# Gathering the tokens of the later expert jobs with an indirect DMA and TensorE transposes instead of one-hot matmuls

### Which function is being tuned?

```python
D_MODEL = 1024; SEQ = 256; N_EXPERTS = 8; TOP_K = 2; D_EXPERT = 3584

def swiglu(h, wg, wu, wd):
    return jnp.einsum('bnf,fd->bnd', jax.nn.silu(jnp.einsum('bnd,df->bnf', h, wg)) * jnp.einsum('bnd,df->bnf', h, wu), wd)

def moe_swiglu(h, router, wg, wu, wd):
    logits = jnp.einsum('bnd,de->bne', h, router).astype(jnp.float32)
    top_v, top_i = lax.top_k(logits, TOP_K)
    probs = jax.nn.softmax(top_v, axis=-1)
    gates = jnp.sum(jax.nn.one_hot(top_i, N_EXPERTS, dtype=jnp.float32) * probs[..., None], axis=-2).astype(h.dtype)
    y = jnp.zeros_like(h)
    for e in range(N_EXPERTS):
        y = y + gates[..., e:e + 1] * swiglu(h, wg[e], wu[e], wd[e])
    return y
...
        hx2 = rms_norm(x, ffn_pre[l]) * (1.0 + sc2) + sh2
        x = x + g2 * rms_norm(channel_mixer(hx2, l, *ffn_params), ffn_post[l])
```

### What does the change do?

- After the first job's gather, GpSimd adds the high and low parts of the tokens back together (`h2_rows`) and stores them to DRAM as 256 rows and one row of zeros.
- In each job, TensorE makes two matmuls of one column after B8 (`index_slots`), which give the token number of each slot less 256; VectorE adds 256, clamps it at zero and converts it to an integer in two small operations, and GpSimd starts an indirect DMA that fetches the 128 rows of 4 KB into `xt`. There are always 11 such transfers; those left over when the loop ends are started behind it with small VectorE copies, and the kernel ends only when all have landed.
- After B13 the job turns step 12, then makes eight transposes of `xt` into the banks (`turn_gathered`), then turns step 13, which stood behind D11 before. ScalarE copies the banks to `xg_hi`, and VectorE subtracts that from the banks for `xg_lo`.
- The 32 one-hot matmuls of a job are gone. ScalarE and VectorE split step 12 ahead of the weights of the unit that follows B13, and step 13 once D11 has been used.

```diff
+        index_f = moe("index_f", [P, 8], F32)
+        index = moe("index", [P, 8], U32)
...
+        h2_rows = place("h2_rows", [P, 2, D], F32, mo[0])
...
+        xt = moe("xt", [P, D], F32)
...
             eng.wait_ge(sem("stored"), 64)
+            eng.wait_ge(sem("tokens_in"), 16 * JOBS)
...
+            def turn_gathered(j):
+
+                eng.wait_ge(sem("tokens_in"), 16 * j + 16)
+                for half in range(2):
+                    for k in range(4):
+                        ins = eng.transpose(mi[2 + half][:, k * P:(k + 1) * P],
+                                            xt[:, (4 * half + k) * P:(4 * half + k + 1) * P], ident[:])
+                    ins.then_inc(sem("gathered"), 1)
+
+            def index_slots():
+
+                for t in range(2):
+                    ins = eng.matmul(mi[3][:, 0:1], one_hot[:, t, :].bitcast(F32), token_of[:, t:t + 1],
+                                     start=(t == 0), stop=(t == 1))
+                ins.then_inc(sem("indexed"), 1)
...
                     if kind == "D":
-                        if st == STEPS - 2:
-
-                            for half in range(2):
-                                eng.wait_ge(sem("xg_hi_done"), 2 * j + 3 + half)
-                                gather(h2_lo, half)
-                            turn(STEPS - 1)
                         down(n, st)
...
+                    if (kind, st) == ("B", 8):
+                        eng.wait_ge(sem("one_hot_ready"), j + 2)
+                        index_slots()
                     if (kind, st) == ("B", STEPS - 1):
 
                         eng.wait_ge(sem("scat_set"), j + 2)
-                        eng.wait_ge(sem("one_hot_ready"), j + 2)
-                        for half in range(2):
-                            gather(h2_hi, half)
+                        turn_gathered(j)
+                        turn(STEPS - 1)
...
+                    if (kind, st) == ("B", STEPS - 1):
+                        turned_hi(st - 1)
                     if (kind, st) == ("D", STEPS - 3):
+                        eng.wait_ge(unit_used, HALVES + j * JU + n + 1)
                         turned_hi(STEPS - 1)
...
-                    if kind == "B" and st >= 1:
+                    if kind == "B" and 1 <= st < STEPS - 1:
                         turned_hi(st - 1)
                     if (kind, st) == ("B", STEPS - 1):
-                        gathered_hi(j + 1)
+                        gathered_hi(2 * j + 4)
...
+                    if (kind, st) == ("B", STEPS - 1):
+                        turned_lo(st - 1)
                     if (kind, st) == ("D", STEPS - 3):
-                        gathered_lo(j + 1)
                         turned_lo(STEPS - 1)
+                        for half in range(2):
+                            x = (slice(None), slice(4 * half, 4 * half + 4), slice(None))
+                            eng.wait_ge(sem("xg_hi_done"), 2 * j + half + 3)
+                            tt(xg_lo[x].rearrange("p k n -> p (k n)"), mi[2 + half][:],
+                               xg_hi[x].rearrange("p k n -> p (k n)"), ALU.subtract).then_inc(sem("xg_cut"), 1)
...
+                    if (kind, st) == ("B", 9):
+                        eng.wait_ge(sem("indexed"), j + 1)
+                        ts_(index_f[:, 0:1], mi[3][:, 0:1], float(S), 0.0, ALU.add, ALU.max).then_inc(sem("index_set"), 1)
+                        eng.wait_ge(sem("index_set"), j + 1)
+                        eng.tensor_copy(index[:, 0:1], index_f[:, 0:1]).then_inc(sem("slots_ready"), 1)
...
             eng.wait_ge(sem("gate_row_in"), 16)
+            for i in range(JOBS - NE):
+                eng.tensor_copy(index_f[:, i + 1:i + 2], index_f[:, 0:1]).then_inc(sem("slots_ready"), 1)
...
+            eng.wait_ge(sem("gathered"), 4)
+            pool.step(tt(h2_rows[:], h2_hi[:].bitcast(F32), h2_lo[:].bitcast(F32), ALU.add))
+            pool.step(eng.memset(xt[0:1, :], 0.0))
+            eng.dma_start(tokens[0:S, :].rearrange("(t p) d -> p t d", p=P), h2_rows[:]).then_inc(sem("tokens_stored"), 16)
+            eng.dma_start(tokens[S:S + 1, :], xt[0:1, :]).then_inc(sem("tokens_stored"), 16)
+            eng.wait_ge(sem("tokens_stored"), 32)
+            for j in range(JOBS):
+                if j:
+                    eng.wait_ge(sem("tokens_in"), 16 * j)
+                eng.wait_ge(sem("slots_ready"), j + 1)
+                eng.indirect_dma_start(xt[:], None, tokens[:, :], bass.IndirectOffsetOnAxis(index[:, 0:1], 0))\
+                   .then_inc(sem("tokens_in"), 16)
...
+        "k_token": (i[:, None] + P * np.arange(2) - S).astype(np.float32),
```

More of the change, by code:

```diff
@@ L370, in trunk_kernel @@
         lg = route("lg", [P, 2, NE], F32)
+        token_of = route("token_of", [P, 2], F32)
         top_v = route("top_v", [P, 2, 8], F32)
@@ L488, in totals @@
                            [[4096, P], [2048 - h, 2], [2 * h, 1024 // (2 * h)], [0, h]])
-        spill = A["spill"]
+        spill, tokens = A["spill"], A["tokens"]
         w_in_src = A["w_in"].rearrange("l (k p) n -> l p k n", p=P)
@@ L657, in _ @@
             eng.dma_start(iota[:], A["k_iota"]).then_inc(sem("route_in"), 16)
+            eng.dma_start(token_of[:], A["k_token"]).then_inc(sem("route_in"), 16)
             for n in range(2, RAW_M):
@@ L986, in _ @@
                     chain(1, ("ms", 0, "ffn_post"), 2, SQ2, ("ms", 1, "mix_pre"), SQ, 0, T, SQ_SEEN[1, "mix_pre"])
-            eng.wait_ge(sem("route_in"), 48)
+            eng.wait_ge(sem("route_in"), 64)
             banks = [mi_of(("logit", t)) for t in range(2)]
@@ L1510, in _, with gathered_hi @@
             first_job_hi(1)
-            def gathered_hi(j):
+            def gathered_hi(count):
                 for half in range(2):
-                    eng.wait_ge(sem("gathered"), 4 * j + half + 1)
+                    eng.wait_ge(sem("gathered"), count + half + 1)
                     copy(xg_hi[:, 4 * half:4 * half + 4, :].rearrange("p k n -> p (k n)"), mi[2 + half][:])\
@@ L2034, in _, with gathered_lo @@
                 eng.memset(acc[:, r % 2, r // 2 * 512:(r // 2 + 1) * 512], 0.0).then_inc(sem("acc_done"), 1)
-            def gathered_lo(j):
+            def gathered_lo():
                 for half in range(2):
-                    eng.wait_ge(sem("gathered"), 4 * j + half + 3)
+                    eng.wait_ge(sem("gathered"), half + 3)
                     eng.tensor_copy(xg_lo[:, 4 * half:4 * half + 4, :].rearrange("p k n -> p (k n)"), mi[2 + half][:])\
@@ L2055, in add_rows @@
                 tt(x, x, mi[2 + r % 2][:], ALU.add).then_inc(sem("acc_done"), 1)
-            gathered_lo(0)
+            gathered_lo()
             first_job_lo(1)
@@ L2230 @@
     A["spill"] = nc.dram_tensor("gates_spill", (16, P, T), F32, kind="Internal").ap()
+    A["tokens"] = nc.dram_tensor("tokens_spill", (S + 1, D), F32, kind="Internal").ap()
     out = nc.dram_tensor("out_x", (1, S, D), F32, kind="ExternalOutput").ap()
```

### Where does the old version spend its time?

One profiled execution on the slowest core, in us unless ns is written; L12 is line 12 of the kernel. 1 busy time (PEld: TensorE's weight loads), 2 busy tenths in 40 slices (PEclk: granted clock), 3 DMA queues, 4 the chain that ended last, 5 costly groups with the idle time before them and its releaser, 6 DMA issues.

```text
span 2279.9 us, 30562 instructions
## 1 busy us (share of the span) xinstructions
PE 2218.4 (97%) x11090; PEld 1825.9 (80%) x11090; DVE 1537.9 (67%) x1470; ACT 1270.6 (56%) x1344; POOL 63.5 (3%) x80
## 2 busy tenths in 40 slices
PE   7999999999999989998899999999999999999997
PEld 4788877578888858898688888888888888888886
DVE  4247545443332243675488888888898998888888
ACT  4333353442322245344467777777777777777776
POOL 0600000000000004000000000000000000000000
PEclk9999999999999999999899999999999999999999
DMA  8432336723332263345799999999999999999997
GB/s 297 163 110 83 107 134 217 277 74 102 102 111 92 94 222 123 100 134 178 246 310 369 346 363 345 364 346 362 346 363 361 348 367 339 371 339 366 343 366 270
DMA packets 438826, 567.07 MB, mean 249 GB/s; under 512 B 15264, under 2 KB 376288, under 8 KB 438496
## 3 DMA queue, kind: packets, MB, share of 16 engines
q1 hardware_dynamic: 432656, 556.49, 71.9%
q10 hardware_dynamic: 5632, 6.93, 0.9%
q0 software_dynamic: 464, 2.63, 0.4%
HBM read 558.64 MB, written 7.34 MB: 248 GB/s over the span
## 4 chain that ended last, share of the span: by engine, by line
PE 51%; DVE 1%; ACT 0%; issue 0%; DVEq 0%; ACTq 0%
PE pj L711 16%; PE pj L713 15%; PE pj L712 15%; PE mi L1026 1%; PE mi L1080 1%; PE mi L1036 0%; PE mi L1037 0%; PE mi L996 0%; PE mi L727 0%; PE mi L833 0%; ACT Y L1159 0%; PE mi L1045 0%; PE mi L1006 0%; DVE w_lo L1582 0%; DVE fin L2105 0%
## 5 line engine op out<-in xcount | busy, mean ns | idle before, releaser
L2066 DVE TENSOR_TENSOR mw_lo<-raw_m,mw_hi 128x2048 fp32r<-128x2048 f32 x378 | 865.6, 2292 | 113.7 <-ACT mw_hi L1159 105.3
L1159 ACT ACTIVATE mw_hi<-raw_m 128x2048 fp32r<-128x2048 f32 x380 | 727.3, 1916 | 170.1 <-PE pj L713 170.1
L1582 DVE TENSOR_TENSOR w_lo<-raw,w_hi 128x1024 fp32r<-128x1024 f32 (+1 forms) x180 | 220.1, 1224 | 379.3 <-ACT w_hi L1159 378.9
L711 PE MATMUL pj<-mw_hi,xg_hi 128*128 128x512 f32 x1008 | 393.0, 390 | 1.3 <-DVE xg_lo L2040 1.3
L713 PE MATMUL pj<-mw_hi,xg_lo 128*128 128x512 f32 x1008 | 393.2, 390 | 0.0
L712 PE MATMUL pj<-mw_lo,xg_hi 128*128 128x512 f32 x1008 | 392.9, 390 | 0.0
L711 PE MATMUL pj<-h_hi,w_hi 128*128 128x512 f32 (+1 forms) x928 | 348.1, 375 | 9.3 <-DVE h_lo L1710 9.3
L712 PE MATMUL pj<-h_lo,w_hi 128*128 128x512 f32 (+1 forms) x928 | 340.7, 367 | 0.0
L713 PE MATMUL pj<-h_hi,w_lo 128*128 128x512 f32 (+1 forms) x928 | 340.5, 367 | 0.0
L1159 ACT ACTIVATE w_hi<-raw 128x1024 fp32r<-128x1024 f32 (+1 forms) x180 | 188.5, 1048 | 250.6 <-PE pj L713 191.2
L711 PEld LDWEIGHTS pj<-mw_hi,xg_hi 128*128 128x128 f32 x1008 | 189.6, 188 | 41.1 <-issue 1.5
(11 more groups left out here) (260 smaller groups left out, 2474.2 us busy)
## 6 DMA issues: line engine op xcount, KB each, us to landing
raw_m<-in_moe_w_gate SPq DMA_DIRECT2D x258, 512.0 KB, 4.8
raw_m<-in_moe_w_up SPq DMA_DIRECT2D x258, 512.0 KB, 5.8
raw_m<-in_moe_w_down SPq DMA_DIRECT2D x126, 1024.0 KB
raw<-in_w_in SPq DMA_DIRECT2D x40, 1024.0 KB
ada_z<-in_ada_w SPq DMA_DIRECT2D x31, 1024.0 KB, 11.8
ada_raw<-in_ada_w SPq DMA_DIRECT2D x17, 1024.0 KB, 7.3
raw<-in_ffn_w_gate SPq DMA_DIRECT2D x11, 1024.0 KB
raw<-in_ffn_w_up SPq DMA_DIRECT2D x11, 1024.0 KB
```

The lines of the kernel that those rows point to most:

```text
L711: eng.matmul(dst, ah, bh, start=first, stop=False)
L1159: return eng.activation(dst, src, func, **kw)
L1582: tt(slot_of(w_lo, h), raw_half(h), slot_of(w_hi, h), ALU.subtract).then_inc(lo_dve, 1)
L2066: tt(mw_lo[n % HL_M][:], raw_m[n % RAW_M][:], mw_hi[n % HL_M][:], ALU.subtract).then_inc(lo_dve, 1)
```

### What were the times without the change?

| | |
|---|---|
| time, median of 3 runs | 2282.7 us (2280.89 to 2282.85) |
| profiled execution | 2281.68 us |
| span of its profile | 2279.9 us |
| TensorE (PE) busy | 2218.4 us, 97% |
| VectorE (DVE) busy | 1537.9 us, 67% |
| ScalarE (ACT) busy | 1270.6 us, 56% |
| GpSimd (POOL) busy | 63.5 us, 3% |
| mean granted TensorE clock | 0.984 of full speed |

### What happened to the run time?

About level: a run takes 0.2% less time than it did.

| | before | changed |
|---|---|---|
| time, median of 15 runs each | 2282.9 us (2279.6 to 2286.3) | 2277.6 us (2273.1 to 2282.2) |
| ratio, 95% interval | | 0.998 (0.9973 to 0.9987) |
| profiled execution | 2281.68 us | 2277.11 us |
| span of its profile | 2279.9 us | 2275.3 us |
| TensorE (PE) busy | 2218.4 us | 2201.6 us |

The kernel is faster by 0.2%, 5.3 us, and 13.7 us were forecast. TensorE's busy time fell by 16.8 us, but the span by 4.6 us only.

What follows compares the result with a forecast made beforehand. The prediction took TensorE's stream to bound the expert loop: 2.65 us saved per job less a 1.0 us stall, net 1.6 us, 15 us in nine; 2282.7 - 15 + 1.5 gives about 2269 us, range 2261 to 2277 us.

Steps and rivals of the forecast that it cites:

- TensorE sets the pace of the loop: Expert loop: TensorE never waits from 1300 to 2250 us, so time taken from its stream is saved nine times over.
- 32 one-hot matmuls for eight transposes and two one-column matmuls, 2.65 us per job: TensorE's stream per job: 3.9 us removed, 1.0 us of transposes and about 0.25 us of one-column matmuls added, leaving 2.65 us.
- The early turn stalls TensorE about 1.0 us per job: Turn of step 13 after B13: VectorE's product comes late, behind a weight split; TensorE stalls an estimated 1.0 us per job.
- GpSimd's work outside the loop's path costs nothing: GpSimd's addition at the loop's start: the forecast sum gave it no term.
- a way to the slower side: GpSimd's indirect transfers queue behind weights or slow VectorE's splits; TensorE waits 3 us or more per job; about 2292 us, slower 0.08.
- The indirect transfer is hidden: Each job's indirect DMA: about twelve units lie between its index and its use, so it should be hidden.
- Surplus gathers, 1.5 us at the end: Behind the loop: two surplus gathers run one after the other against output stores, costing with small copies perhaps 1.5 us.

### Why was the prediction wrong?

The change was forecast at 2269 us (2261 to 2277); it took 2277.6 us against 2282.9 us before. The direction was right and the gain 5.3 instead of 13.7 us. **The main cause of the small gain:** TensorE's saving was real, 2.25 us per job and 20.3 us in nine, but costs that the change brought with it took most of it back: 9.3 us for the turn of step 13, which was moved forward and stalled TensorE in every job, 4.3 us for one addition on GpSimd in the first job, and 1.8 us for the surplus gathers at the end. With the turn of step 13 alone put back behind the down unit, the changed kernel took 2269.5 us; with that, without GpSimd's addition (which leaves out the low part of the tokens) and with only the needed gathers, it took 2261.7 us, 21.5 us below the 2283.2 us of the kernel before in the same runs.

The stall was forecast at its right size, so it is not why the forecast missed. Of the 8.4 us by which the gain fell short, 4.3 us are the addition, for which the sum had no term, 3.6 us a saving per job that was sized too large, and 0.3 us the surplus gathers, 8.2 us together.

- **TensorE sets the pace of the loop: right.** Time taken from its stream moved the end of every job. With the stall removed a job took 121.76 instead of 124.01 us, and TensorE waited for nobody.
- **32 one-hot matmuls for eight transposes and two one-column matmuls, 2.65 us per job: right in kind, too large.** It was 124.01 - 121.76 = 2.25 us. The larger part of the error is that the one-hot matmuls were priced by their busy time, 3.9 us, but held the stream for 3.54 us only, from the start of a group to the start of what follows it. The index was priced by two matmul records per job and has four (36 in nine jobs): it held the stream for 0.45 and not 0.25 us. The transposes held it for 0.87 and not 1.0 us. Over nine jobs the error is 3.6 us.
- **The early turn stalls TensorE about 1.0 us per job: right.** The profile shows 0.86 us of idle matmul time, and putting the turn back shortened a job by 1.03 us. The product that it needs waits for a VectorE weight split in progress. In nine jobs this is 9.3 us, the largest of the costs; it was priced, and accepted as part of the change.
- **GpSimd's work outside the loop's path costs nothing: wrong, and this was the step that failed most.** The sum had no term for the one addition of 128x2048 elements at the start of the loop. While it ran (4.66 us) VectorE's weight split, an instruction with two SBUF operands, hardly got on: it took 5.94 instead of 2.29 us and ended 2.15 us behind the addition. TensorE then waited 2.27 us before a scatter and ran mostly at half clock for about 4 us (mean granted clock 0.57 from 1163 to 1167 us), and the first job was 4.3 us too long. Without the addition the first job was as short as the others (122.79 us) and the kernel took 2274.5 us; the addition alone, put into the kernel before, made it 4.2 us slower. The contention was named only as a way to the slower side, and laid to the indirect transfers. Those did not do it: GpSimd spends 2.6 us on each in the loop, and without the addition no split was longer than 2.295 us.
- **The indirect transfer is hidden: right.** It takes 9.2 us to land, is started 28 us before the transposes that read it (first start 1236.4 us, first transposes 1264.5 us), and TensorE never waited for it.
- **Surplus gathers, 1.5 us at the end: about right.** From the first output store to the end it was 6.8 us instead of 5.0 us; the last gather was issued at 2269.08 us, and with nine gathers the stretch was 4.5 us. In the kernel without the addition it was 8.0 us, so this cost is not steady.

The sum of the traces of the kernels before and changed: nine jobs at -1.2 us, +4.3 us in the first, +1.8 us at the end and +0.1 us ahead of the loop make -4.6 us, the difference of the spans (2275.3 - 2279.9 us).

The Trainium skill, in "SBUF — State Buffer", section "Who interferes with whom", says that a VectorE instruction with two SBUF inputs contends with a GpSimd instruction that reads SBUF, while one with at most one SBUF input outside the 2-port modes does not. The traces agree on both: the split (two SBUF inputs) finished 2.15 us behind the addition in each of the three kernels with it, and the product `he` (one input in SBUF, one in PSUM), which ran wholly inside the addition in the kernel before with the addition alone, took its usual 0.41 us. The Trainium skill, in "GPSIMD Engine Reference", section "3.1 Elementwise — side-by-side cycle accounting", gives 4497 ns for an addition of 2048 fp32 elements per partition, and the three traces show 4.66 to 4.92 us. By the exclusive lock on the shared ports that the Trainium skill states in "SBUF — State Buffer", section "Who interferes with whom", the end of the split would have been estimated at about the end of the addition plus its own 2.3 us, and 2.15 us behind it was measured.

What stays open: that the wait caused the fall of the clock. The three profiles with the addition all have the fall less than 1 us after TensorE resumed, and the profiles of before and of the two kernels without the addition have none there; no run had the one without the other. The shorter waits of 0.86 us at the end of each job were not followed by a fall: the changed kernel's granted clock is 1.00 from 1170 to 2240 us. Of the 4.3 us the fall makes about 1.7 us, an estimate from the 0.57 in 4 us (4 x (1 - 0.57)), and the wait makes most of the rest.

### What carries over to other kernels?

An engine that is "free" is priced by what it shares: before moving work to GpSimd, look at which VectorE instructions with two SBUF operands will run beside it, and add to one of them what is left of the GpSimd instruction when it starts. When a step is moved forward in a full engine's stream, read from the timeline when its input is ready and what filler stands between; here one microsecond of filler too little, nine times, cost more than anything else that the change brought, and leaving the turn where it stood gave 8 us. Work that is left over from a fixed count of slots costs time at the end unless it ends before the last store does.

### What did the runs show of the hardware that was not expected?

- A VectorE `tensor_tensor` of two SBUF operands (128x2048 fp32, 2.29 us) that started during a GpSimd addition of SBUF operands did almost nothing until that had ended: 5.94, 5.90 and 5.93 us in three kernels, each ending 2.15 us behind the addition. In two of them a GpSimd memset of 0.94 us ran behind the addition, during the same split, and added nothing to that 2.15 us.
- A wait of 2.2 to 2.3 us in an otherwise gapless stream of matmuls was followed, in the three profiles that had it there, by a stretch at 1.2 GHz (mean granted clock 0.57 over 4 us in the changed kernel).
- A matmul of fp32 operands with one moving column (written twice per job) shows as four records per job, two for each, at 0.125 us of busy time a record.
- An indirect gather of 128 rows of 4 KB beside 360 GB/s of weight traffic landed after 9.2 us (median of eleven); the least was 4.7 us in the same kernel.
